# Gate and up of five feed-forward stages as seven block products a pair of steps

### Which function is being tuned?

```python
D_MODEL, SEQ, CTX_LEN, D_FF = 1024, 256, 256, 2816
...
def swiglu_2(x, w_gate, w_up, w_down):
    return (jax.nn.silu(x @ w_gate) * (x @ w_up)) @ w_down

def macaron_ffn(xs, g, shift, scale, gate, w_gate, w_up, w_down):
    return xs + 0.5 * gate * swiglu_2(modulate(xs, g, shift, scale), w_gate, w_up, w_down)
```

### What does the change do?

Steps 2 and 3, 5 and 6, and 8 and 9 of each of the five stages become pairs. In a pair, gate (columns B11 over B21, by halves of the contraction) and up (B12 over B22) are 512 columns wide, and the four token-half outputs come from seven products of 128 tokens x 512 contraction x 512 columns instead of eight. The factors on the token side are x_sums (four sums of quarters of the normalised input, made once a stage by VectorE and split into high and low parts). The factors on the weight side are B11, B21, B22 and the sums T1 = B11 + B12, T3 = B12 + B22, T2 = B11 + T3, T4 = B21 + T2. GpSimd makes the sums with accumulating transfers from one on-chip block to another, so a pair loads six 1 MB blocks for gate and up (B11 three times: for itself, and as the start of T1 and T2). The outputs are put together by ScalarE copies from the accumulating bank between products (part_a, part_b, part_c) and VectorE additions. Down products of both steps of a pair run in the single step after it. Some side work of the stages (the final norm of the first block, gate rows, statistics made ahead) moves to other steps, and some buffers are put elsewhere to make room.

```diff
+PAIRS = {n: (2, 5, 8) for n in ("b0_ctx", "b0_ffn0", "b0_ffn1", "b1_ffn0", "b1_ffn1")}
...
+def ring_items(name):
+
+    items, owed = [], []
+    for unit in units(name):
+        kind, s = unit
+        if kind == "one":
+            items += [("g", s, 0), ("g", s, 1)] + [("d", q) for q in owed]
+        else:
+            items += [(b, s) for b in ("B11", "B21", "T2", "T1", "T3")] + [("d", owed[0])] + [("T4", s), ("B22", s)]
+            items += [("d", q) for q in owed[1:]]
+        owed = steps_of(unit)
+    return items + [("d", q) for q in owed]
+
...
+def load_items(name):
+
+    items, owed, all_units = [], [], units(name)
+    for k, unit in enumerate(all_units):
+        kind, s = unit
+        pair = all_units[k + 1][1] if k + 1 < len(all_units) and all_units[k + 1][0] == "pair" else None
+        if kind == "one":
+            items += [("g", s, 0), ("g", s, 1)]
+        items += [("d", q) for q in owed[:1]]
+        if pair is not None:
+            items += [("T1", pair), ("B12", pair), ("T2", pair)]
+        items += [("d", q) for q in owed[1:]]
+        if pair is not None:
+            items += [("B11", pair), ("B22", pair), ("B21", pair)]
+        owed = steps_of(unit)
+    return items + [("d", q) for q in owed]
+
+
+BLOCKS = ["B12", "B22", "B21", "T1", "T2"]
...
+BLOCKS = ["B12", "B22", "B21", "T1", "T2"]
+HOME = dict(T2=0, B12=1, B22=2, B21=3, T1=4, T3=1, T4=3)
+ADDED = dict(T1="B12", T3="B22", T2="T3", T4="T2")
+HELD_BY = dict(T2="T4", B12="T3", B22="B22", B21="T4", T1="T1")
+FACTOR = dict(T1=0, T2=1, T3=2, B22=3)
...
-            def load(n):
-
-                if n >= SLOTS:
-                    sp.wait_ge(lo_ready, n - SLOTS + 1)
-                sp.dma_start(raw[:, n % SLOTS, :], wts[n]).then_inc(landed[n % SLOTS], 16)
+            def load(k):
+
+                if loads[k][0] == "raw":
+                    r = loads[k][1]
+                    if r >= SLOTS:
+                        sp.wait_ge(lo_ready, users[r - SLOTS] + 1)
+                    sp.dma_start(raw[:, r % SLOTS, :], wts[k]).then_inc(landed[r % SLOTS], 16)
+                else:
+                    _, i, name, s = loads[k]
+                    firsts = PAIRS[ops[i][1]]
+                    if s == firsts[0]:
+                        if name == "T1":
+                            sp.wait_ge(x_summed, before(i, "paired") + 1)
+                        sp.wait_ge(x_new, before(i, "x"))
+                        if before(i, "c"):
+                            sp.wait_ge(c_new, before(i, "c"))
+                    else:
+                        sp.wait_ge(lo_ready, ring_at[i, (HELD_BY[name], firsts[firsts.index(s) - 1])] + 1)
+                    sp.dma_start(blocks[HOME[name]], wts[k]).then_inc(block_landed[HOME[name]], 16)
 
...
+                def summed(block, s, o, first):
+
+                    n, f = at(block, s), FACTOR[block]
+                    pe.wait_ge(lo_ready, n + 1)
+                    pe.wait_ge(x_lo_ready, before(i, "paired") + 1)
+                    for q in range(4):
+                        w = slice(q * NB, (q + 1) * NB)
+                        m = products(o, x_hi[:, f, q, :], x_lo[:, f, q, :], w_hi[:, n % SLOTS, w], w_lo[:, n % SLOTS, w], first and q == 0, q == 3)
+                    m.then_inc(w_used, 1)
...
+                def pair(s, owed):
+
+                    g = number(s)
+                    a, b = bank(use[name, f"A{s}"]), None
+                    plain("B11", s, a, 0, 0, True)
+                    b = bank(use[name, f"B{s}"])
+                    plain("B21", s, b, 4, 0, True)
+                    for q in owed:
+                        turn_hid(q)
+                    pe.wait_ge(part_out, 3 * g + 1)
+                    summed("T2", s, a, False)
+                    o = bank(use[name, f"C{s}"])
+                    summed("T1", s, o, True)
+                    pe.wait_ge(part_out, 3 * g + 2)
+                    summed("T3", s, a, False)
+                    down_all(owed[0])
+                    pe.wait_ge(part_out, 3 * g + 3)
+                    plain("T4", s, a, 4, 1, False)
+                    pe.wait_ge(up_second, g + 1)
+                    summed("B22", s, o, False)
+                    for q in owed[1:]:
+                        down_all(q)
...
+                for k, (kind, s) in enumerate(plan):
+                    owed = steps_of(plan[k - 1]) if k else []
+                    if k == 0:
+                        continue
+                    if kind == "pair":
+                        pair(s, owed)
+                        continue
+                    after = plan[k - 1][1] if plan[k - 1][0] == "pair" else None
+                    gate_up(s, 0, 0, after)
+                    gate_up(s, 0, 1)
+                    for q in owed:
+                        turn_hid(q)
+                    gate_up(s, 1, 0)
+                    gate_up(s, 1, 1)
+                    for q in owed if s < STEPS - 1 else owed[:-1]:
+                        down_all(q)
+                    if "rows_first" not in prm and s == GATE_AT:
                         gate_rows(i, name, prm)
+                down(STEPS - 2, 0, 0)
+                if not early:
...
+                def part(block, s, to):
+
+                    act.wait_ge(w_used, at(block, s) + 1)
+                    fn(to, wrk[:, use[name, f"A{s}"] % BANKS, :], ACT.Copy).then_inc(part_out, 1)
+
+                def pair(s, owed):
+
+                    g, n = number(s), at("B11", s)
+                    split_to(n + 2)
+                    part("B11", s, part_a)
+                    split_to(n + 4)
+                    for q in owed:
+                        hid_high(q)
+                    part("T2", s, part_b)
+                    split_to(n + 5)
+                    act.wait_ge(gate_first, g + 1)
+                    fn(part_d, part_d, ACT.Silu).then_inc(e_ready, 1)
+                    split_to(n + 6)
+                    part("T3", s, part_c)
+                    split_to(n + 8)
+                    act.wait_ge(w_used, at("T4", s) + 1)
+                    fn(part_a, wrk[:, use[name, f"A{s}"] % BANKS, :], ACT.Silu).then_inc(e_ready, 1)
+                    split_to(n + 9)
...
+                def factors():
+
+                    a11, a12, a21, a22 = (shifted[:, 4 * k:4 * k + 4, :] for k in range(4))
+                    steps.link(tt(x_sums[:, 0], a21, a22, ALU.subtract))
+                    steps.link(tt(x_sums[:, 1], x_sums[:, 0], a11, ALU.subtract))
+                    steps.link(tt(x_sums[:, 2], a11, a21, ALU.subtract))
+                    tt(x_sums[:, 3], x_sums[:, 1], a12, ALU.add).then_inc(x_summed, 1)
+
+                def factors_low():
+
+                    dve.wait_ge(x_hi_ready, before(i, "paired") + 1)
+                    tt(x_lo[:], x_sums, x_hi[:].bitcast(F32), ALU.subtract).then_inc(x_lo_ready, 1)
...
+                def pair(s, owed):
+
+                    g, n = number(s), at("B11", s)
+                    bank_of = lambda label: wrk[:, use[name, f"{label}{s}"] % BANKS, :]
+                    split_to(n + 4)
+                    dve.wait_ge(w_used, at("B21", s) + 1)
+                    dve.wait_ge(part_out, 3 * g + 1)
+                    dve.wait_ge(x_lo_ready, before(i, "paired") + 1)
+                    if s != PAIRS[name][0]:
+                        dve.wait_ge(pair_done, g)
+                    tt(part_d, bank_of("B"), part_a, ALU.add).then_inc(gate_first, 1)
+                    for q in owed:
+                        hid_low(q)
+                    split_to(n + 6)
+                    dve.wait_ge(part_out, 3 * g + 3)
+                    tt(part_e, bank_of("C"), part_c, ALU.subtract).then_inc(up_second, 1)
+                    split_to(n + 8)
+                    dve.wait_ge(up_second, g + 1)
+                    done_pairs[0] += 2
+                    dve.wait_ge(e_ready, e0 + done_pairs[0])
+                    tt(pair_hid[:, 1, :], part_e, part_a, ALU.mult).then_inc(taken, 2)
+                    dve.wait_ge(w_used, at("B22", s) + 1)
+                    tt(part_b, bank_of("C"), part_b, ALU.subtract).then_inc(taken, 1)
+                    dve.wait_ge(taken, use[name, f"C{s}"] + 1)
+                    tt(pair_hid[:, 0, :], part_b, part_d, ALU.mult).then_inc(pair_done, 1)
+                    split_to(n + 9)
...
+            def block_sums(i, name):
+
+                for k, s in enumerate(PAIRS[name]):
+                    g = starts[i]["pairs"] + k
+
+                    def add(which):
+                        pool.dma_start(blocks[HOME[which]], blocks[HOME[ADDED[which]]], accum_op=ALU.add).then_inc(added[which], 16)
+
+                    pool.wait_ge(block_landed[HOME["T1"]], 16 * (g + 1))
+                    pool.wait_ge(block_landed[HOME["B12"]], 16 * (g + 1))
+                    add("T1")
+                    pool.wait_ge(block_landed[HOME["B22"]], 16 * (g + 1))
+                    pool.wait_ge(added["T1"], 16 * (g + 1))
+                    add("T3")
```

(285 more changed lines are left out.)

131 lines of the change are left out of this document (98 added, 33 removed).

### What did one profiled run look like?

One profiled execution on the slowest core, in us unless ns is written; L12 is line 12 of the kernel. 1 busy time (PEld: TensorE's weight loads), 2 busy tenths in 40 slices (PEclk: granted clock), 3 DMA queues, 4 the chain that ended last, 5 costly groups with the idle time before them and its releaser, 6 DMA issues. The chain is left out here.

```text
span 3574.0 us, 45127 instructions
## 1 busy us (share of the span) xinstructions
PE 3487.5 (98%) x18564; PEld 2960.8 (83%) x18564; DVE 2211.7 (62%) x2603; ACT 1712.6 (48%) x2073; POOL 113.8 (3%) x116
## 2 busy tenths in 40 slices
PE   9999999999999998999999999999999999999999
PEld 7889888888888887888889878888888678888887
DVE  5776656676667677576677555555556555545655
ACT  5454454544645446545454354545453454545543
POOL 0001100000000000000001100000000000000000
PEclk9999999999999999999999999999999999999999
DMA  7642156664476763676742145555554135454453
GB/s 271 239 154 79 60 202 234 216 231 176 156 271 252 258 226 123 224 282 227 280 178 93 60 177 189 182 184 183 183 175 154 60 142 189 172 189 164 156 209 130
DMA packets 90554, 654.63 MB, mean 183 GB/s; under 512 B 10096, under 2 KB 10224, under 8 KB 11632
## 3 DMA queue, kind: packets, MB, share of 16 engines
q1 hardware_dynamic: 79344, 574.15, 44.2%
q0 software_dynamic: 11008, 77.60, 6.0%
HBM read 650.66 MB, written 1.05 MB: 182 GB/s over the span
## 5 line engine op out<-in xcount | busy, mean ns | idle before, releaser
L2013 DVE TENSOR_TENSOR w_lo<-raw,w_hi 128x2048 fp32r<-128x2048 f32 x540 | 1234.2, 2290 | 614.5 <-ACT w_hi L1382 614.3
L1382 ACT ACTIVATE w_hi<-raw 128x2048 fp32r<-128x2048 f32 (+1 forms) x542 | 1032.7, 1909 | 499.2 <-PE acc L584 401.1
L582 PE MATMUL wrk<-w_hi,h_hi 128*128 128x512 f32 (+1 forms) x2400 | 939.6, 391 | 15.8 <-issue 5.4
L584 PE MATMUL wrk<-w_hi,h_lo 128*128 128x512 f32 (+1 forms) x2400 | 923.9, 385 | 0.0
L583 PE MATMUL wrk<-w_lo,h_hi 128*128 128x512 f32 (+1 forms) x2400 | 922.4, 384 | 0.0
L582 PEld LDWEIGHTS wrk<-w_hi,h_hi 128*128 128x128 f32 x2400 | 451.5, 188 | 105.2 <-issue 14.2
L584 PEld LDWEIGHTS wrk<-w_hi,h_lo 128*128 128x128 f32 x2400 | 451.3, 188 | 91.4
L583 PEld LDWEIGHTS wrk<-w_lo,h_hi 128*128 128x128 f32 x2400 | 452.1, 188 | 84.1 <-issue 0.2
L582 PE MATMUL acc<-w_hi,hid_hi 128*128 128x512 f32 (+1 forms) x1160 | 452.8, 390 | 4.6 <-DVE hid_lo L2115 4.5
L584 PE MATMUL acc<-w_hi,hid_lo 128*128 128x512 f32 (+1 forms) x1160 | 450.0, 388 | 0.0
L583 PE MATMUL acc<-w_lo,hid_hi 128*128 128x512 f32 (+1 forms) x1160 | 449.6, 388 | 0.0
(11 more groups left out here) (298 smaller groups left out, 4005.5 us busy)
## 6 DMA issues: line engine op xcount, KB each, us to landing
raw<-in_wts SPq DMA_DIRECT2D x541, 1024.0 KB, 4.8
arena<-in_mods POOLq DMA_DIRECT2D x72, 1024.0 KB, 5.1
const<-in_const SPq DMA_DIRECT2D x1, 2112.0 KB, 17.1
c<-in_bias POOLq DMA_DIRECT2D x8, 256.0 KB, 3.0
x<-in_x SPq DMA_DIRECT2D x2, 512.0 KB, 6.5
c<-in_c SPq DMA_DIRECT2D x1, 1024.0 KB, 4.8
out<-x SPq DMA_DIRECT2D x2, 512.0 KB, 2.6
row<-in_rows SPq DMA_DIRECT2D x1, 512.0 KB, 17.8
```

The lines of the kernel that those rows point to most:

```text
L582: nc.tensor.matmul(o, l_h, r_h, start=first, stop=False, skip_group_check=True)
L584: return nc.tensor.matmul(o, l_l, r_h, start=False, stop=last, skip_group_check=True)
L1382: return nc.scalar.activation(o, i, f, **kw)
L2013: tt(w_lo[:, ns % SLOTS, :], raw[:, ns % SLOTS, :], w_hi[:, ns % SLOTS, :].bitcast(F32), ALU.subtract).then_inc(lo_ready, 1)
```

### How long did it take before?

| | before |
|---|---|
| measured time, median of 3 (lowest to highest) | 3579.99 us (3577.64 to 3580.52) |
| span of the profiled execution | 3574.0 us |
| TensorE matmul busy | 3487.5 us, 98% |
| VectorE busy | 2211.7 us, 62% |
| ScalarE busy | 1712.6 us, 48% |
| GpSimd busy | 113.8 us, 3% |
| mean granted TensorE clock | 0.997 of full speed |
| moved by transfers | 654.63 MB, mean 183 GB/s |

### Faster or slower?

The edit cost 6.9% of the run time.

The kernel became slower: 3827.76 us (median of 4 runs, 3823.5 to 3830.37) against 3580.23 us, a ratio of 1.0693 with a 95% interval of 1.0678 to 1.0708. The span of the profiled execution went from 3574.0 to 3828.5 us and the mean granted TensorE clock from 0.997 to 0.964.

What follows compares the result with a forecast made beforehand. TensorE was taken to bound the kernel; 40.8 us of matmuls saved, but waits for T2 eat this and about 1.7 us more in each of 15 pairs, 25 us slower: 3605 us, range 3538 to 3670 us.

Steps and rivals of the forecast that it cites:

- What bounds the stages, and the matmuls saved: Feed-forward steps: TensorE busy 16.40 of 16.40 us; each pair drops one product of 2.72 us, 40.8 us over 15 pairs.
- The sums on a chain that ends in T2: Between pairs: B22 loads after a late split, then T3 and T2 are added in turn, ending near 52 to 55 us.
- the wait for T2: At each pair: TensorE waits 3 to 6 us, eating the 2.72 us saved and 0.3 to 3.3 us more.
- The step behind it: Length of each sum: 5.7 us for reading two operands, beside 1.9 us of landing; 7 to 8 us each.
- the engines' load over three steps: Transfers of three steps: 11 loads of 2.87 us and four sums of 5.7 us, 54 us against TensorE's 46.3 us.
- Its rate of 366 GB/s for loads at full share: Transfer engines: half a share moved 183 GB/s, so a full one about 366, or 2.87 us for 1 MB.
- the way named to the other side: Sums cost about 5 us, the chain ends in time, 40.8 us saved, about 3540 us; faster by over 0.2%: 0.38.

### Why was the prediction wrong?

The way was right (slower), the size was not: 25 us forecast, 248 us measured, outside a range that ended at 3670 us. The main cause is that TensorE waits in every pair for the sum T2, the end of a chain of a load and two sums on transfer engines that other transfers fill: with the four sums left out, the kernel took 3593.42 us, 232 us less.

**What bounds the stages, and the matmuls saved: right.** TensorE was full before, at 0.227 us a matmul, and 15 pairs save 40.8 us of it. With all weight sums left out, the profile accounts for the time: 40.8 us saved, 32 us of new waits and 17 us of half clock, 8 us slower against 12 in the spans.

**The sums on a chain that ends in T2: right as a mechanism, and the main cause.** Without the four sums the ratio to the kernel before fell from 1.0693 to 1.0044, which is the 232 of the 248 us. ScalarE had waited for T2 once in each pair, 223.7 us in all.

**The term that was mis-sized: the wait for T2, put at 3 to 6 us a pair.** It measured 11.3 us a pair on average (169.2 us of TensorE's waits in 15 pairs). In the second and third pairs of a stage it was 11.3 to 12.9 us in eight of ten (2.5 and 4.8 us in two, where TensorE had already waited behind gate rows), in the first pairs 12.5 to 14.5 us, with 8.2 to 9.5 us more in two waits for the pieces ahead of it, for which the prediction had no term. The step behind it took each sum of the chain at 7 to 8 us, about the length it has alone: left to itself a sum did take 6.93 us. In the second pair of b0_ffn1 the load of B22 took 12.50 us and T3 12.51 us, because other loads and, beside B22, the sum T1 were on the same engines at the same time, which were busy to 0.98. The prediction left 12.5 us from the landing of B22 to the need for T2 (37 to 49.5) and 15 to 18 us for T3 and T2. In that pair T2 was needed 4.4 us before TensorE ran out of work, the time from its landing to the next matmul. B22 landed 7.7 us before that moment, and T3 and T2 took 20.5 us with the gaps; the difference is the wait, 12.85 us.

The prediction had added up the engines' load over three steps (54 us against 46.3 us) and drawn nothing from it for the single links. Its rate of 366 GB/s for loads at full share was low: full engines moved 429 GB/s of loads alone and 209 GB/s of a sum alone, by which the same 11 loads and 4 sums would take an estimated 47 us. So on the mean the transfers just fit; it is the burst between two pairs that fills the engines. The runs show the sharing. Leaving out T1 brought 55 us (3768.99 us), and B22 then landed in 6.81 us in a pair where the chain had not waited for T1's end. Leaving out T4, of the same size but added after the burst and not waited for by T2, brought nothing (3832.65 us). Loading B22 earlier brought 14 us (3811.08 us): the time moved into other links.

The Trainium skill, in "DMA: Bandwidth & Descriptors", section "SWDGE vs HWDGE vs iDMA", says that each transfer engine goes in turns between the queues that GpSimd's transfers and the others' feed. This trace agrees: while the bytes of T3 and of loads moved together, the full engines carried 274 GB/s, and turns of equal bytes at 429 and 209 GB/s would make an estimated 281.

**A term that was missing: the clock.** Behind each long wait the granted clock stood at 0.50 (1.2 GHz) and matmuls started 0.43 us apart, not 0.23. Over all stretches at that clock from 2150 us on TensorE was busy 119.87 us, so some 60 us are lost. A wait for data was priced as its own length alone, and by this estimate cost about a quarter more.

**A second one: side work and the first pair.** Gate rows at step 7 of two stages hold ScalarE ahead of the next piece's split, and TensorE waits 4.8 to 4.9 us there; the loads of a stage's first pair are issued together, and TensorE waits 3 to 4 us for the first piece of the pair even without sums. With the pairs taken out and the rest of the change kept, the kernel took 3603.94 us, 24 us more than before, some of it from the order at a stage's end, which the pairs avoid. So the way named to the other side (sums as short as a plain load, 3540 us) was not open: with no sums at all the kernel still took 3593.42 us.

What stays open: how much of the burst is due to loading B11 three times, which was not tried, why T3, issued into full engines, started to move only after some 4 us, and how the 232 us part exactly into bytes and order. Sums of half the width took 97 us off (3728.26 us), less than the 118 to 178 us that were expected if bytes alone made the chain long, and more than the 60 us at most if they didn't.

### What carries over to other kernels?

When matmuls are traded for transfers, size each transfer on the critical chain at the load of the moment it runs in, not at its lone time nor at the mean share: here a mean share of 0.50 left no room, since the added loads and sums all fall between the same two points. Look for the last link of the chain (here T2, needed third in the pair but made by the third sum in a row) and count what must land before it. And price a wait of TensorE with the half clock behind it.

### What did the runs show of the hardware?

- An accumulating transfer of 1 MB between on-chip blocks took 6.93 us from issue to landing with nothing beside it. While its bytes moved, the 16 transfer engines were full (share 1.04) at 209 GB/s; loads alone filled them (1.01) at 429 GB/s. So a sum costs the engines about twice what a load of the same size does (429 / 209). The Trainium skill, in "Collectives: The Full Stack", section "The bandwidth ceiling: the fold count and why AG ≠ RS ≠ AR", says of rings between ranks that a reduce-scatter's add needs two source reads and so runs at about half the rate of an all-gather's copy; this trace agrees for a sum inside one core.

- The same 1 MB sum took from 6.9 us (T2 in the kernel after) to 14.7 us (T3 with T1 left out), and a 1 MB load from 4.9 us (median of the plain pieces) to 16 us (the first pair of a stage with no sums, its loads issued together), by what ran beside it.
